# Query-key-value stage: first four units from the input before its division by the root

**Profile.** How to read it: one execution, slowest core, us unless ns; L and a number is a source line. 1 busy time by engine, 2 the same in 40 slices (tenths; PEclk the granted TensorE clock), 3 DMA queues, 4 the chain that set the end, 5 groups by cost and what they waited for, 6 DMA issues and landing times. The chain is left out here.

```text
span 2941.7 us, 41421 instructions
## 1 busy us (share of the span) xinstructions
PE 2803.8 (95%) x17106; PEld 2296.1 (78%) x17106; DVE 1494.4 (51%) x2080; ACT 1180.8 (40%) x1876; POOL 966.0 (33%) x510
## 2 busy tenths in 40 slices
PE   6999998999999989999989999999889999999999
PEld 5788876888888867878778788888677778888887
DVE  5565556447616455655664476265595552531120
ACT  4563754334313235536543333132334652342231
POOL 1363021014534413630210144444272324344433
PEclk8999998999999999999999999999899999999999
DMA  5102202333423241012023334232522223333332
GB/s 169 56 4 71 72 1 73 93 108 93 119 78 100 69 116 57 3 71 72 1 73 97 111 93 118 76 102 64 132 79 63 64 63 90 102 94 98 96 86 79
DMA packets 414364, 235.85 MB, mean 80 GB/s; under 512 B 24052, under 2 KB 404578, under 8 KB 413538
## 3 DMA queue, kind: packets, MB, share of 16 engines
q1 hardware_dynamic: 413298, 233.18, 27.4%
q10 hardware_dynamic: 880, 0.02, 0.0%
HBM read 226.88 MB, written 6.29 MB: 79 GB/s over the span
## 5 line engine op out<-in xcount | busy, mean ns | idle before, releaser
L2227 POOL TENSOR_TENSOR WLO<-RAW,WHI 128x1024 fp32r<-128x1024 f32 (+1 forms) x199 | 521.9, 2629 | 967.5 <-ACT WHI L2063 967.5
L145 PE MATMUL PS<-HHI,WHI 128*128 128x512 f32 x1920 | 757.3, 394 | 3.6 <-DVE WLO L2897 2.2
L147 PE MATMUL PS<-HHI,WLO 128*128 128x512 f32 x1920 | 749.4, 390 | 0.0
L146 PE MATMUL PS<-HLO,WHI 128*128 128x512 f32 x1920 | 749.3, 390 | 0.0
L145 PEld LDWEIGHTS PS<-HHI,WHI 128*128 128x128 f32 x1920 | 361.7, 188 | 88.3 <-issue 7.7
L2063 ACT CAST WHI<-RAW 128x1024 fp32r<-128x1024 f32 (+1 forms) x202 | 221.6, 1101 | 510.2 <-PE PS L147 497.7
L146 PEld LDWEIGHTS PS<-HLO,WHI 128*128 128x128 f32 x1920 | 361.8, 188 | 76.1 <-issue 2.7
L147 PEld LDWEIGHTS PS<-HHI,WLO 128*128 128x128 f32 x1920 | 361.4, 188 | 75.5
L2216 DVE TENSOR_TENSOR X<-X,PS 128x512 f32<-128x512 f32 x48 | 33.0, 688 | 334.2 <-PE PS L147 334.2
L2199 DVE SCALAR_TENSOR_TENSOR ACC<-GP,PARS,ACC 128x512 f32<-128x512 f32 x88 | 163.0, 1853 | 3.1
L145 PE MATMUL PS<-MHI,WHI 128*128 128x512 f32 x384 | 150.7, 393 | 8.2 <-DVE LHID L2157 4.2
(11 more groups left out here) (484 smaller groups left out, 5123.6 us busy)
## 6 DMA issues: line engine op xcount, KB each, us to landing
RAW<-in_w_up SPq DMA_DIRECT2D x88, 512.0 KB, 3.7
RAW<-in_w_in SPq DMA_DIRECT2D x82, 512.0 KB, 3.9
RAW<-in_w_mlp SPq DMA_DIRECT2D x64, 512.0 KB, 3.8
RAW<-in_w_down SPq DMA_DIRECT2D x32, 704.0 KB, 4.4
RAW<-in_w_in SPq DMA_DIRECT2D x20, 1024.0 KB, 5.0
RAW<-in_w_gate SPq DMA_DIRECT2D x32, 512.0 KB, 3.9
RAW<-in_w_out SPq DMA_DIRECT2D x24, 512.0 KB, 4.9
x_kept<-X SPq DMA_DIRECT2D x2, 2048.0 KB, 9.1
```

What stands on the lines that cost most here:

```text
L145: e.matmul(out, wh, xh, start=first and n == 0, stop=False)
L146: e.matmul(out, wh, xl, start=False, stop=False)
L147: last = e.matmul(out, wl, xh, start=False, stop=final and n == len(quads) - 1)
L2227: pool.tensor_tensor(slot(WLO, u), source(u), slot(WHI, u), ALU.subtract).then_inc(lo_s, 1)
```

**Old kernel.**

- time, median of 3 runs: 2934.04 us (2930.65 to 2941.35)
- the profiled execution's own time: 2943.49 us
- its span: 2941.7 us
- TensorE busy (matmul): 2803.8 us, 95%
- VectorE busy: 1494.4 us, 51%
- ScalarE busy: 1180.8 us, 40%
- GpSimd busy: 966.0 us, 33%
- mean granted TensorE clock: 0.979
- first-layer stage, 20 to 30 us: TensorE busy, clock: 3.59 us, 0.50
- the same, 30 to 42.2 us: 10.76 us, 0.67
- the same, 42.2 to 60.6 us: 18.40 us, 1.00

**Reference program.**

```python
def _rmsnorm(x, w):
    y = x * lax.rsqrt(jnp.mean(x * x, axis=-1, keepdims=True) + EPS)
    return y * w

h = _rmsnorm(x, mix_norm[l])          # (1, 512, 1024)
p = h @ w_in[l]
(qkv, z, beta_r, a_r, ...) = _split(p, IN_SIZES)
qkv = jax.nn.silu(_dwconv(qkv, dn_conv))   # 5 taps over the tokens
q, k, v = _split(qkv, (512, 512, 512))
q = _l2norm(heads(q)) * 128 ** -0.5
k = _l2norm(heads(k))
```

**Change tried.** Units 0 to 3 are made from X times the norm's weight, not yet divided by the root, k by k with all three products. Their weights come in four sets of transfers (k 0, 1, 2 to 3, 4 to 7, each for the four units) and are split in five pieces, the first three on VectorE, the last two on GpSimd. The divided input is made later in the same buffers, for the narrow product and the other units. The sums of units 0 to 3 are multiplied by the root in PSUM ahead of their convolution. The warming of the logarithm's table is gone, and the loads of units 4 to 7 wait until the first four are split. The new semaphores' names are left out here.

```diff
...
+        pieces = ((0, 1), (1, 2), (2, 4), (4, 6), (6, 8))
+        landed_with = (0, 1, 2, 3, 3)
+
         def low_ready(e, u):
-            e.wait_ge(lo_dve, u + 1) if u < N else e.wait_ge(lo_pool, u - N + 1)
+            e.wait_ge(lo_pool, u - N + 1)
+
+        def first_free(e):
+            e.wait_ge(S["first_lo"], 3)
+            e.wait_ge(S["first_lo_pool"], 2)
 
         with nc.Block() as block:
 
             @block.sync
             def _(sp):
                 def load(u):
-                    if u >= N:
+                    if u >= 2 * N:
                         low_ready(sp, u - N)
                     sp.dma_start(RAW[:, u % N], wl[:, :, tiles[u] * P:(tiles[u] + 1) * P]).then_inc(loaded[u % N], 16)
 
-                for u in range(N):
-                    load(u)
+                for p, (k0, k1) in enumerate(((0, 1), (1, 2), (2, 4), (4, 8))):
+                    for u in range(N):
+                        sp.dma_start(RAW[:, u, k0:k1, :], wl[:, k0:k1, tiles[u] * P:(tiles[u] + 1) * P]).then_inc(loaded[p], 16)
                 sp.dma_start(WBA[:, :, :], wl[:, :, T * P:T * P + 16]).then_inc(S["wba_in"], 16)
                 sp.dma_start(XD[:, :, :], X[:, :, :]).then_inc(x_kept, 16)
+                first_free(sp)
                 for u in range(N, T):
                     load(u)
                 sp.wait_ge(x_kept, 16)
@@ -392,9 +401,8 @@
             @block.scalar
             def _(act):
                 def high(u):
-                    act.wait_ge(loaded[u % N], 16 * (u // N + 1))
-                    if u >= N:
-                        act.wait_ge(used, u - N + 1)
+                    act.wait_ge(loaded[u % N], 16 * (u // N + N))
+                    act.wait_ge(used, u - N + 1)
                     act.copy(WHI[:, u % N], RAW[:, u % N]).then_inc(hi_s, 1)
 
                 def silu(i):
@@ -405,20 +413,40 @@
                     act.wait_ge(S["silus"], n + 1)
                     act.activation(SQ[n], x(tiles[n]), ACT.Square).then_inc(S["squares"], 1)
 
+                def raw_high(k):
+                    act.activation(pair[0][:, k, :], X[:, k, :], ACT.Copy, scale=PAR[:, MIX + k:MIX + k + 1]).then_inc(S["u_hi"], 1)
+
+                def first_high(p):
+                    k0, k1 = pieces[p]
+                    act.wait_ge(loaded[landed_with[p]], 16 * N)
+                    act.copy(WHI[:, :, k0:k1, :], RAW[:, :, k0:k1, :]).then_inc(S["first_hi"], 1)
+
+                def normed_high(k):
+                    act.wait_ge(S["x_normed"], k + 1)
+                    act.wait_ge(S["u_used"], k + 1) if k < K - 1 else act.wait_ge(used, 4)
+                    act.copy(pair[0][:, k, :], TK[k % 4]).then_inc(S["x_hi"], 1)
+
+                raw_high(0)
+                raw_high(1)
+                first_high(0)
+                first_high(1)
+                raw_high(2)
+                first_high(2)
+                raw_high(3)
                 act.wait_ge(S["eps_set"], 1)
-                act.activation(WARM[:, :], EPS[:, :], ACT.Ln).then_inc(S["warm"], 1)
                 act.wait_ge(S["x_sums"], 1)
                 act.activation(RS[:, :], PS[:, 6, :], ACT.Ln, scale=1.0 / (K * P), bias=EPS[:, 0:1]).then_inc(S["x_root"], 1)
                 act.wait_ge(S["x_root"], 1)
                 act.activation(RS[:, :], RS[:, :], ACT.Exp, scale=-0.5).then_inc(S["x_root"], 1)
-                high(0)
-                for k in range(K):
-                    if 0 < k + 1 < N:
-                        high(k + 1)
-                    act.wait_ge(S["x_normed"], k + 1)
-                    act.copy(pair[0][:, k, :], TK[k % 4]).then_inc(S["x_hi"], 1)
+                first_high(3)
+                first_high(4)
+                raw_high(4)
                 act.wait_ge(S["wba_in"], 16)
                 act.copy(WB[:, :, 0:16], WBA[:, :, :]).then_inc(S["wba_hi"], 1)
+                for k in range(K):
+                    normed_high(k)
+                    if k + 5 < K:
+                        raw_high(k + 5)
                 for u in range(4, 8):
                     high(u)
                 act.wait_ge(S["x_lo"], K)
@@ -502,25 +530,22 @@
                     last.then_inc(S["values_turned"], 1)
 
                 pe.matmul(PS[:, 6, :], C[:, ONES, :], SS, start=True, stop=True).then_inc(S["x_sums"], 1)
-                for k in range(K):
-                    pe.wait_ge(S["x_hi"], k + 1)
-                    for i in range(4):
-                        if k == 0:
-                            pe.wait_ge(hi_s, i + 1)
-                        wh, wl, xh, xl = quad(i, k)
-                        pe.matmul(PS[:, i, :], wh, xh, start=k == 0, stop=False)
+                for p, (k0, k1) in enumerate(pieces):
+                    pe.wait_ge(S["first_lo"], p + 1) if p < 3 else pe.wait_ge(S["first_lo_pool"], p - 2)
+                    for k in range(k0, k1):
+                        pe.wait_ge(S["u_lo"], k + 1)
+                        for i in range(4):
+                            last = product(pe, PS[:, i, :], [quad(i, k)], first=k == 0, final=k == K - 1)
+                            if k == K - 1:
+                                last.then_inc(used, 1)
+                        if k < K - 1:
+                            last.then_inc(S["u_used"], 1)
+                pe.wait_ge(S["wba_lo"], 1)
                 for k in range(K):
                     pe.wait_ge(S["x_lo"], k + 1)
-                    for i in range(4):
-                        if k == 0:
-                            low_ready(pe, i)
-                        wh, wl, xh, xl = quad(i, k)
-                        pe.matmul(PS[:, i, :], wh, xl, start=False, stop=False)
-                        last = pe.matmul(PS[:, i, :], wl, xh, start=False, stop=k == K - 1)
-                        if k == K - 1:
-                            last.then_inc(used, 1)
-                pe.wait_ge(S["wba_lo"], 1)
-                narrow_product(pe, PS[0:32, 7, :], WB, pair).then_inc(S["ba_done"], 1)
+                    for j in range(2):
+                        last = pe.matmul(PS[0:32, 7, :], WB[:, k, :], pair[j][:, k, :], start=k + j == 0, stop=k + j == 8)
+                last.then_inc(S["ba_done"], 1)
                 dense(4)
                 pe.wait_ge(S["ba_kept"], 1)
                 pe.wait_ge(S["x_root"], 1)
@@ -549,6 +574,9 @@
                     dve.wait_ge(used, i + 1)
                     if i >= 4:
                         dve.wait_ge(S["silus"], i - 3)
+                    else:
+                        dve.tensor_tensor(src, src, RS[:, :], ALU.mult).then_inc(S["scaled"], 1)
+                        dve.wait_ge(S["scaled"], i + 1)
                     w = lambda tap: PAR[:, t + tap * 12:t + tap * 12 + 1]
                     dve.tensor_scalar(acc, src, w(2), None, ALU.mult).then_inc(S["taps"], 1)
                     for n, tap in enumerate((0, 1, 3, 4)):
@@ -560,6 +588,15 @@
                 def low_of_input(k):
                     dve.wait_ge(S["x_hi"], k + 1)
                     dve.tensor_tensor(pair[1][:, k, :], TK[k % 4], pair[0][:, k, :], ALU.subtract).then_inc(S["x_lo"], 1)
+
+                def raw_low(k):
+                    dve.wait_ge(S["u_hi"], k + 1)
+                    dve.scalar_tensor_tensor(pair[1][:, k, :], X[:, k, :], PAR[:, MIX + k:MIX + k + 1], pair[0][:, k, :], ALU.mult, ALU.subtract).then_inc(S["u_lo"], 1)
+
+                def first_low(p):
+                    k0, k1 = pieces[p]
+                    dve.wait_ge(S["first_hi"], p + 1)
+                    dve.tensor_tensor(WLO[:, :, k0:k1, :], RAW[:, :, k0:k1, :], WHI[:, :, k0:k1, :], ALU.subtract).then_inc(S["first_lo"], 1)
 
                 def unit(n):
                     dve.wait_ge(S["roots"], n + 1)
@@ -573,22 +610,27 @@
                 a = TMP[:, 1, :]
                 chunks = lambda ap: ap.rearrange("p (c n) -> p c n", n=8)
                 dve.memset(EPS[:, :], 1e-6).then_inc(S["eps_set"], 1)
+                raw_low(0)
+                raw_low(1)
+                first_low(0)
+                first_low(1)
+                raw_low(2)
+                first_low(2)
+                raw_low(3)
                 dve.wait_ge(S["x_root"], 2)
                 for k in range(K):
                     if k >= 4:
                         dve.wait_ge(S["x_lo"], k - 3)
                     dve.scalar_tensor_tensor(TK[k % 4], X[:, k, :], PAR[:, MIX + k:MIX + k + 1], RS[:, :], ALU.mult, ALU.mult).then_inc(S["x_normed"], 1)
-                    if k + 1 >= N:
-                        low_of_input(k + 1 - N)
-                        u = k + 1 - N
-                        if u < N:
-                            dve.wait_ge(hi_s, u + 1)
-                            dve.tensor_tensor(WLO[:, u], RAW[:, u], WHI[:, u], ALU.subtract).then_inc(lo_dve, 1)
-                for k in range(K - N + 1, K):
-                    low_of_input(k)
-                dve.wait_ge(S["wba_hi"], 1)
-                dve.tensor_tensor(WB[:, :, 16:32], WBA[:, :, :], WB[:, :, 0:16], ALU.subtract).then_inc(S["wba_lo"], 1)
```

(24 more changed lines are left out.)

**Forecast.** TensorE was taken to bound the stage after its start, but its 6.5 us gain to be mostly lost on VectorE's chain: 2.3 us left in the first layer, perhaps 2.9 in the second, about 5 us, giving 2929 us (2920 to 2937).

**After the run.** New time over old: 1.0014, so close to no change.

| | before | after |
|---|---|---|
| median of 20 runs each | 2936.66 us (2930.65 to 2942.26) | 2941.24 us (2937.20 to 2945.09) |
| ratio, with its 95% interval | | 1.0014 (1.0008 to 1.0020) |
| span of the profiled execution | 2941.7 us | 2935.3 us |

A forecast was written before the change was run, and what follows sets the result against it.

The forecast's parts named there:

- the forecast gain: Convolutions on VectorE: 2.3 us gained in the first layer, perhaps 2.9 in the second, together about 5 us.
- TensorE bounds the stage as long as VectorE and ScalarE keep ahead: Query-key-value stage: TensorE waits for operands at the start, then bounds it while VectorE and ScalarE keep ahead.
- The four units end 6.5 us earlier, held by GpSimd's splits: First layer, units 0 to 3: products end at about 50.5 instead of 57.0 us, held by GpSimd's last splits.
- the 39.7 forecast: Head of the stage, first layer: GpSimd splits the last two weight pieces late, put at about 39.7 us.
- The convolutions start 1.5 us behind the last product: VectorE: convolutions start only when the divided input's last low half is made, some 1.5 us after the products.
- 2.1 less and so 4.4 left: Before the scalings, first layer: 6.5 us gained, less about 1.5 for the late convolutions, less 0.6 of idle time.
- Three scalings of 0.7 us take 2.1 us off the gain behind the copy: VectorE's convolution chain: scaling the sums by the root takes 3 x 0.7 us off the convolutions' gain.
- The first logarithm came late although TensorE was there already: Unit sums before the change, first layer: first sum's logarithm at 95.48 us, although TensorE had come at 94.43.
- TensorE arrives 6.5 us early at the unit sums and waits there: Unit sums: TensorE will arrive 6.5 us earlier and wait there, so little of this reaches the end.
- The wait costs nothing more than itself: Unit sums: TensorE's early arrival ends in a wait; the prediction gave no further cost for it.

**Why the prediction was wrong.**

The prediction was 2929 us, about 5 us faster; measured was 2941.24 against 2936.66 us, a ratio of 1.0014 (1.0008 to 1.0020), and the range, which ended at 2937, did not hold it. Of the 12.2 us between forecast and result 2.6 are not the change's: the forecast was taken off a median of three runs, 2934.04 us, and twenty runs of the kernel before gave 2936.66.

**The main cause.** Times in the stage are counted from the start of the input's sum of squares. With the change TensorE reaches the eight unit sums 3.5 to 4.3 us earlier, but the first of the logarithms that free the sums' banks comes only 0.8 us earlier in the first layer and 1.3 in the second, as VectorE must first rewrite the input and then scale four sums, and its convolutions lose by this nearly all that the early products gave. TensorE waits 2.7 us in each layer, and behind the wait the granted clock falls to half for 3.4 us, so that two sums took 3.1 to 3.4 instead of 2.0 us. Both happened in both layers of both traces of the changed kernel, and in neither layer of the trace of before. Without the fall the stage would have ended 0.6 to 1.3 us earlier than before, as it did with spare products put into the wait (115.66 and 115.67 us against 116.24 and 116.93); with it, it ended at 116.77 to 117.33 us, a mean of 0.4 us later in each layer (from 0.2 earlier to 0.8 later). Three runs bear this out: the eleventh unit's products moved ahead of the sums gave 0.9977 of the time before (0.9967 to 0.9988), while the same move without the change gave 1.0001; the four scalings left out gave 0.9963 (0.9949 to 0.9977); the spare products in the wait gave 0.9992 (0.9980 to 1.0003), which the whole time alone does not tell apart from the 1.0008 of the changed kernel's second timing.

In both layers together the forecast gain was 5.2 us. With the clock held by the spare products the stage ended 1.8 us earlier, so 3.4 us were lost on the way to the sums; the fall of the clock made of this 0.8 us later; and at the end of the next stage the changed kernel was 3 us late, which is in part open (below).

**Point by point.**

- *TensorE bounds the stage as long as VectorE and ScalarE keep ahead.* Right, and it was VectorE's chain that fell behind.
- *The four units end 6.5 us earlier, held by GpSimd's splits.* Too much: 4.5 us in the first layer of one trace of the changed kernel, 4.9 to 5.7 in the three other layers. This is the term of the sum that was most mis-sized on VectorE's way. GpSimd had its first piece at 39.0 us, near the 39.7 forecast, but it was not what held TensorE. From the first product on TensorE ran 3.1 to 6.1 us at half clock, at 0.43 us a product instead of 0.227, and came to the second half of the products 0.7 to 1.9 us after that piece. Where it came there sooner, it then waited 0.4 us for VectorE's low half of the undivided input. The forecast had neither.
- *The convolutions start 1.5 us behind the last product.* Right: in the first layer the first scaling starts at 53.53 us and the last product ends at 51.98. VectorE's own rewriting of the input, which ran without a gap from 42.3 to 53.5 us (11.21 us busy of 11.30 in a stretch where it was 0.54 before), held them. Of the four units' gain the copy behind the first convolution kept 2.15 us, 2.35 less, where the forecast had 2.1 less and so 4.4 left.
- *Three scalings of 0.7 us take 2.1 us off the gain behind the copy.* Right: 0.74 each. The fourth, ahead of the copy, is part of the 2.35. Together they leave no gain in the first layer (the eighth SiLU 65.25 us into the stage, 65.19 before) and 0.4 us in the second (65.51 and 65.91), where the forecast kept 2.3 and 2.9 us.
- *The first logarithm came late although TensorE was there already.* A misreading: before the change that logarithm, at 95.48 us, had waited 0.76 us for TensorE's first sum. That is why the logarithm gained a little although the SiLU ahead of it did not.
- *TensorE arrives 6.5 us early at the unit sums and waits there.* Right in place; it arrived 3.5 to 4.3 us early, also because it waited 0.7 to 1.1 us for the low half of the fifth unit's weights from GpSimd, where it had no such wait before. At the sums it waited 2.7 us.
- *The wait costs nothing more than itself.* The sum had no term for it, and this is the step that turned the sign at the end of the stage: 1.3 us in each layer. The forecast took TensorE's pace behind the wait from before, where it never waited. The granted clock was 1.00 ahead of the wait, 0.54 behind it, and 1.00 where products filled it. The Trainium skill, page "TensorE: Matmul & The Clock Gate", section "Part 1: The HAM clock gate", says that the array's clock is set by how busy it has been recently, with a lower level after idling. By that rule a wait that looks free can be followed by slow products, and the traces agree with that.

**What stays open.** To the end of the stage the loss is 0.4 us in a layer, 0.8 in all, of the 4.1 us that the ratio gives; the two layers of the one trace of before differ by 0.7 us themselves. More lies in the stage that follows: from the last product of this stage to the last of that one it took 120.7 and 121.5 us in one trace of the changed kernel and 122.6 in both layers of the other, 120.8 in both layers before. Its length went with the time at half clock: 3.4 us of it in the four layers without the change (before, and before with the eleventh unit moved), 3.4, 6.8, 10.2 and 10.2 us with it. That stage in the first layer, of before and then of the second trace of the changed kernel (its length, then TensorE, its weight loads, VectorE, ScalarE and GpSimd busy with their counts, the granted clock, 0.99 and 0.96, and the DMA share and rate):

```profile
139.22:259.98 120.76, 109.67 (x1982) 101.35 (x1980) 69.86 (x154) 62.83 (x203) 71.93 (x86) 0.99 0.06 20
```

```profile
139.42:261.97 122.55, 111.63 (x1982) 103.56 (x1980) 69.87 (x154) 63.13 (x203) 72.11 (x86) 0.96 0.06 19
```

At its end the changed kernel is 1.5 us late in a layer, 3 us in both, which is within the interval of the whole (2.3 to 5.9 us). Whether the change brings those falls of the clock about, or two traces caught them by chance, was not tried: the run with spare products had 3.4 us in both layers, the one without the scalings 6.8 and 3.4, and the one with the eleventh unit moved 6.8 and 10.2.

**What to carry to other kernels.**

Bringing work forward for the engine that bounds a stage pays only as far as the next thing it waits for comes forward too: follow the chain of the other engines to that wait and add what the change puts on them. A wait of the matrix engine has a price beyond its length when the clock falls behind it, so a gap is best filled by moving later, independent products into it; here that took the ratio of the changed kernel from 1.0008 (0.9996 to 1.0019) to 0.9977 (0.9967 to 0.9988). And when runs scatter by more than the effect, compare the same stretch in several traces, not two spans, and take no forecast off a median of three.

**What the hardware showed.**

A wait of 2.7 us, after some sixty microseconds at a granted clock of 1.00, was enough for the clock to fall, in four layers of four; waits of 0.7 to 1.1 us earlier in the same stage left it at 1.00. Twelve products without any use, 3.33 us of work, kept it up through the wait, and the stage ended 1.1 to 1.7 us earlier. And the length of the following stage, in every trace, went with the time at half clock: 120.7 to 120.8 us with 3.4 us of it, 121.2 to 121.5 with 6.8, 122.6 with 10.2.
